# A decoder step's feed-forward: TensorE's loop written out, three banks for the down products, output turned chunk by chunk, and out and up weights split a stage ahead

**Trace summary.** One profiled execution on the slowest core, in us unless ns is written; L12 is line 12 of the kernel. 1 busy time (PEld: TensorE's weight loads), 2 busy tenths in 40 slices (PEclk: granted clock), 3 DMA queues, 4 the chain that ended last, 5 costly groups with the idle time before them and its releaser, 6 DMA issues. The chain is left out here.

```text
span 2445.8 us, 32469 instructions
## 1 busy us (share of the span) xinstructions
PE 2173.7 (89%) x12936; PEld 1828.0 (75%) x12936; DVE 1068.1 (44%) x1987; ACT 500.1 (20%) x954; POOL 456.9 (19%) x174
## 2 busy tenths in 40 slices
PE   5599898789997679997899997969999999999996
PEld 3388687333334369996788886969999999999995
DVE  1756065556552316665111114254445434444544
ACT  2332065243432101111111001022111111011010
POOL 0202011024453022111111002103221222122120
PEclk9799989699998779998999998989999999999998
DMA  7211154100014231111423222112111111111101
GB/s 268 78 44 59 36 175 152 44 1 1 1 35 148 85 129 53 43 39 44 112 78 103 77 88 102 43 39 69 35 52 51 34 53 35 53 35 52 51 18 72
DMA packets 136003, 164.55 MB, mean 67 GB/s; under 512 B 11202, under 2 KB 108227, under 8 KB 131316
## 3 DMA queue, kind: packets, MB, share of 16 engines
q1 hardware_dynamic: 125574, 110.13, 14.8%
q0 software_dynamic: 7552, 48.16, 5.7%
q10 hardware_dynamic: 2768, 4.70, 0.5%
HBM read 149.38 MB, written 17.87 MB: 68 GB/s over the span
## 5 line engine op out<-in xcount | busy, mean ns | idle before, releaser
L242 PE MATMUL psall<-hT,ring_short 128*128 128x344 f32 x1536 | 500.6, 326 | 31.6 <-DVE work_short L302 11.9
L244 PE MATMUL psall<-hT,ring_short 128*128 128x344 f32 x1536 | 494.3, 322 | 0.0
L243 PE MATMUL psall<-work_short,ring_short 128*128 128x344 f32 x1296 | 417.6, 322 | 0.0
L237 POOL TENSOR_TENSOR ring_short<-ring,ring_short 128x2048 fp32r<-128x2048 f32 (+3 forms) x49 | 201.3, 4108 | 1039.7 <-DVE ring_short L232 1023.5
L242 PEld LDWEIGHTS psall<-hT,ring_short 128*128 128x128 f32 x1536 | 292.4, 190 | 33.2 <-issue 19.6
L244 PEld LDWEIGHTS psall<-hT,ring_short 128*128 128x128 f32 x1536 | 292.1, 190 | 0.0
L243 PEld LDWEIGHTS psall<-work_short,ring_short 128*128 128x128 f32 x1296 | 246.6, 190 | 0.6
L2727 DVE SCALAR_TENSOR_TENSOR xT<-psall,mod,xT 128x344 f32<-128x344 f32 (+1 forms) x264 | 151.3, 573 | 129.4 <-PE psall L244 126.4
L242 PE MATMUL psall<-work_short,work_short 128*128 128x344 f32 x480 | 160.9, 335 | 0.0
L1113 POOL TENSOR_TENSOR ring<-ring 128x1024 f32<-128x1024 f32 x50 | 120.8, 2415 | 208.7 <-ACT ring L1256 158.5
L243 PE MATMUL psall<-xT_short,ring_short 128*128 128x344 f32 x480 | 155.1, 323 | 0.0
(11 more groups left out here) (385 smaller groups left out, 3837.7 us busy)
## 6 DMA issues: line engine op xcount, KB each, us to landing
ring<-in_ada_w SPq DMA_DIRECT2D x24, 1024.0 KB, 6.5
ring<-in_w_up SPq DMA_DIRECT2D x44, 512.0 KB, 5.1
ring<-in_w_in SPq DMA_DIRECT2D x20, 512.0 KB, 4.0
work<-in_w_down SPq DMA_DIRECT2D x10, 1024.0 KB, 5.0
x_spill<-xT SPq DMA_DIRECT2D x1, 4128.0 KB, 17.3
xT<-x_spill SPq DMA_DIRECT2D x1, 4128.0 KB, 15.4
work<-in_x_prompt ACTq DMA_DIRECT2D x1, 4096.0 KB
work<-in_w_in SPq DMA_DIRECT2D x8, 512.0 KB, 5.1
```

Of the source, the lines that this page charges most:

```text
L237: return eng.tensor_tensor(lo, src, hi, ALU.subtract)
L242: pe.matmul(out, w[0], x[0], start=first, stop=False)
L243: pe.matmul(out, w[0], x[1], start=False, stop=False)
L244: return pe.matmul(out, w[1], x[0], start=False, stop=last)
```

**Starting point.**

- time, median of 3 runs: 2451.02 us (2441.14 to 2451.17)
- time of the profiled execution: 2447.62 us, span 2445.8 us
- TensorE busy (matmul): 2173.7 us, 89%
- VectorE, ScalarE, GpSimd busy: 1068.1, 500.1, 456.9 us
- out projection: its first matmul: 1504.7 us after the start
- root of the second norm (ScalarE) ends: 1616.4 us
- feed-forward: first up product: 1634.8 us
- last down result added into x: 2416.9 us

**Computes.**

```python
D_MODEL, SEQ, DEC_BATCH, D_FF, CONV_W = 1024, 1024, 8, 2816, 3
...
    mix = sigmoid(parts[12]) * (o_nsa @ w_br_nsa) + sigmoid(parts[13]) * (o_hg @ w_br_hg)
    x = x + g1[:, None, :] * (mix @ w_out)
    h2 = modulate(rms_norm(x, norm_ffn), sh2, sc2)
    f_out, conv_new = conv_ffn(h2, w_up, conv_w, conv_b, w_down, conv_buf0)
    x = x + g2[:, None, :] * f_out
...
def conv_ffn(h, w_up, conv_w, conv_b, w_down, buf):
    t = h.shape[1]
    u, v = jnp.split(h @ w_up, 2, axis=-1)
    u_ext = jnp.concatenate([buf.astype(u.dtype), u], axis=1)
    y = conv_b
    for j in range(CONV_W):
        y = y + conv_w[j] * u_ext[:, j:j + t]
    return (jax.nn.silu(y) * v) @ w_down, u_ext[:, -(CONV_W - 1):]
```

**Patch.**

- `OutWeights` takes the first two tiles of `w_out` into `stage_mix`: loaded once its seventh tile is done, cut by VectorE between its last two tiles, low parts by GpSimd. `UpWeights` tile 0 is loaded, cut (by ScalarE) and its low part made in the out projection.
- The last tile of the second norm is squared, summed and rooted by chunks; logarithm and exponential use one table.
- In the feed-forward the states are turned behind the first tile. TensorE's loop over the groups is written out; the other engines keep theirs. The down products use three banks (2, 6 and 7), one for each chunk; bank 2 is also that of u's third chunk.
- The last group of down products runs chunk by chunk (tokens 640 to 1031, then 128 to 639, then 0 to 127), with two banks; the tails' turns and the output's turns stand between its products, and ScalarE copies them out. `hidden_piece` makes the hidden values of the last tile in pieces between the additions of the group before. `stage_output` goes away.

The diff, cut to its core; what it removes and is left out here stands in the listing above.

```diff
--- before.py
+++ after.py
@@ -268,6 +268,32 @@
...
+    def square_last(self, act, added):
+
+        for c in range(3):
+            cols = slice(c * CH, (c + 1) * CH)
+            act.wait_ge(added, 3 * KT - 2 + c)
+            act.activation(self.sq[1][:, cols], self.s.xT[:, KT - 1, cols], ACT.Square).then_inc(self.squared, 1)
+
+    def sum_last(self, pe):
+
+        for c in range(3):
+            pe.wait_ge(self.squared, KT + c)
+            pe.matmul(self.s.ps[self.banks[c]][:, 0:CH], self.s.ones[:, :], self.sq[1][:, c * CH:(c + 1) * CH],
+                      start=False, stop=True).then_inc(self.summed, 1)
+
+    def root_by_chunks(self, act):
+
+        s = self.s
+        act.preload_act_table_set("natural_log_exp_and_others")
+        for c in range(3):
+            cols = slice(c * CH, (c + 1) * CH)
+            act.wait_ge(self.summed, KT + c)
+            s.act_chain.link(act, act.activation(self.logs[:, cols], s.ps[self.banks[c]][:, 0:CH], ACT.Ln,
+                                                 bias=s.eps[:, 0:1], scale=1.0 / D))
+            act.activation(self.rstd[:, cols], self.logs[:, cols], ACT.Exp, scale=-0.5).then_inc(self.rstd_ready, 1)
+        act.wait_ge(self.rstd_ready, 3)
@@ -2165,7 +2191,29 @@
...
+class OutWeights:
...
+    def load(self, sp, n):
+        sp.dma_start(self.raw[n % 2], self.w[:, :, n * P:(n + 1) * P]).then_inc(self.loaded[n % 2], 16)
+
+    def take_high(self, v, n):
+        v.wait_ge(self.loaded[n % 2], 16 * (n // 2 + 1))
+        high(v, self.hi[n % 2], self.raw[n % 2]).then_inc(self.cut, 1)
+
+    def take_low(self, pool, n):
+        pool.wait_ge(self.cut, n + 1)
+        low(pool, self.lo[n % 2], self.raw[n % 2], self.hi[n % 2]).then_inc(self.split, 1)
+
+
+def stage_mix(nc, s, T, gate_weights, out_weights):
 
 
 
...
+            sp.wait_ge(product_done, 12 * (KT - 1))
+            for n in range(2):
+                out_weights.load(sp, n)
...
+            for n in range(2):
+                out_weights.take_low(pool, n)
@@ -2321,22 +2375,21 @@
...
-            for h in range(2):
-                body(KT - 2 + h, h, 0, False)
+            body(KT - 2, 0, 0, False)
+            for n in range(2):
+                out_weights.take_high(v, n)
+            body(KT - 1, 1, 0, False)
@@ -2344,13 +2397,12 @@
...
-            for n in range(2):
-                sp.dma_start(raw[n], w[:, :, n * P:(n + 1) * P]).then_inc(loaded[n], 16)
             sp.dma_start(s.xT[:, :, :], T["x_spill"]).then_inc(x_in, 16)
+            up_weights.load(sp, 0, 0)
@@ -2359,8 +2411,9 @@
...
-                pool.wait_ge(cut, n + 1)
-                low(pool, w_lo[n % 2], raw[n % 2], w_hi[n % 2]).then_inc(split, 1)
+                if n >= 2:
+                    weights.take_low(pool, n)
+            up_weights.take_low(pool, 0, 0)
@@ -2389,27 +2442,26 @@
...
-            norm.sum(pe, KT - 1)
+            norm.sum_last(pe)
...
-            for n in range(KT):
+            for n in range(KT - 1):
                 act.wait_ge(added, 3 * n + 3)
                 norm.square(act, n)
-            norm.root(act)
+
+            act.wait_ge(up_weights.loaded[0], 32)
+            act.wait_ge(made, 3 * (KT - 1))
+            act.activation(up_weights.split[0][0], up_weights.raw[0], ACT.Copy).then_inc(up_weights.cut, 1)
+            norm.square_last(act, added)
+            norm.root_by_chunks(act)
...
+    def take_low(self, pool, f, h):
+        pool.wait_ge(self.cut, f + 1)
+        low(pool, self.split[h][1], self.raw[h], self.split[h][0]).then_inc(self.low_made, 1)
...
+    DOWN = (2, 6, 7)
...
+    chunks = ((5 * P, TOK - 5 * P), (P, 4 * P), (0, P))
+    halves = [(t, half) for t in (5, 6, 7, 8, 1, 2, 3, 4, 0) for half in range(2)]
...
+    DONE = 24 * (GR - 1)
...
-        body(GR, 1, False, True)
...
+            for i in range(0, 2 * TT, 2):
+                t = halves[i][0]
+                sp.wait_ge(y_copied, i + 2)
+                dst = T["y_prompt"][0, t * P:(t + 1) * P] if t < TT else T["y_sample"][:, 0]
+                sp.dma_start(dst, y_out[t][0:rows_of(t), :]).then_inc(sent, 16)
+            sp.wait_ge(y_last, 1)
+            sp.dma_start(T["y_prompt"][0, 0:P, D // 2:D], y_out[0][:, D // 2:D]).then_inc(sent, 16)
@@ -2555,12 +2625,13 @@
...
+
+            def turn_states():
...
+                        turn_states()
...
+                                wait(pe, added, 24 * (g - 1))
...
-                            pe.wait_ge(added, 24 * (g - 1) + 3 * n + c + 1)
+                            if n == 0 and c == 0 and up:
+                                pe.wait_ge(u_read, 6 * g + 7)
+                                pe.wait_ge(copied, 1)
+                            wait(pe, added, 24 * (g - 1) + 3 * n + c)
                             for e in range(2):
-                                last = product(pe, s.ps[6 + (3 * n + c) % 2][:, 0:CH], [w[:, e, n * P:(n + 1) * P] for w in weights],
+                                last = product(pe, s.ps[DOWN[c]][:, 0:CH], [w[:, e, n * P:(n + 1) * P] for w in wd],
                                                (aH[1 - par][:, e, cols], aL[1 - par][:, e, cols]), e == 0, e == 1)
                             last.then_inc(d_made, 1)
...
-            groups(pe, body)
...
+            body(0, 0, True, False)
+            for g in range(1, GR):
+                body(g, g % 2, True, True)
+
...
+            def turn_half(i):
+                t, half = halves[i]
...
+                if t == TT:
+                    pe.wait_ge(dec_made, 1)
+                for j in range(4):
+                    last = pe.transpose(s.ps[i % 6][0:rows_of(t), j * P:(j + 1) * P],
+                                        x[:, 4 * half + j, t * P:t * P + rows_of(t)], s.ident[:, :])
+                last.then_inc(y_turned, 1)
+
+            pe.wait_ge(dn_split, GR)
+            pe.wait_ge(a_ready, 2 * GR)
+            for c, (at, m) in enumerate(chunks):
+                cols = slice(at, at + m)
+                for n in range(KT):
+                    i = KT * c + n
+                    pe.wait_ge(added, DONE + i + 1)
+                    for e in range(2):
+                        last = product(pe, s.ps[6 + i % 2][:, 0:m], [w[:, e, n * P:(n + 1) * P] for w in wd_last],
+                                       (aH[0][:, e, cols], aL[0][:, e, cols]), e == 0, e == 1)
+                    last.then_inc(d_made, 1)
+                    if c == 0 and n < 6:
+                        turn_tails(n)
+                    if c > 0:
+                        pe.wait_ge(added, DONE + 2 + KT * c)
+                        turn_half(i - KT)
+            pe.wait_ge(added, DONE + 2 + 2 * KT + 4)
+            turn_half(2 * TT)
+            pe.wait_ge(added, DONE + 2 + 3 * KT)
+            turn_half(2 * TT + 1)
@@ -2645,6 +2753,16 @@
...
+            for g in range((FT + 3) // 4):
+                n = min(4, FT - 4 * g) * P
+                act.wait_ge(turned, g + 2)
+                act.activation(rows[0:NB + 2, 512 * g:512 * g + n], s.ps[g][0:NB + 2, 0:n], ACT.Copy).then_inc(copied, 1)
+            for i, (t, half) in enumerate(halves[:-1]):
+                act.wait_ge(y_turned, i + 1)
+                act.activation(y_out[t][0:rows_of(t), half * 512:(half + 1) * 512], s.ps[i % 6][0:rows_of(t), :],
+                               ACT.Copy).then_inc(y_copied, 1)
+            act.wait_ge(y_copied, 2 * TT + 1)
+            act.dma_start(T["y_prompt"][0, 0:P, 0:D // 2], y_out[0][:, 0:D // 2]).then_inc(sent, 16)
@@ -2658,16 +2776,16 @@
...
-
             v.sem_inc(v_read, 1)
             v.sem_inc(conv_v, 1)
             v.sem_inc(added, 2)
-            cut_up(0, 0, 1)
             norm.scale_and_take_low(v)
+
+            def take_states():
@@ -2697,6 +2815,23 @@
...
+            def hidden_piece(n, f, h, par):
+
+                whole, hi, lo = (t[par][:, h, :] for t in (a, aH, aL))
+                if n < 3:
+                    cols = slice(n * CH, (n + 1) * CH)
+                    wait(v, silu_done if n == 0 else None, f + 1 if n == 0 else 0)
+                    v.wait_ge(v_made, 3 * f + n + 1)
+                    v.tensor_tensor(whole[:, cols], y[:, cols], s.ps[3 + n][:, 0:CH], ALU.mult).then_inc(v_read, 1)
+                elif n == 3:
+                    v.wait_ge(v_read, 3 * f + 4)
+                    ch.link(v, high(v, hi, whole))
+                elif n < 7:
+                    cols = slice((n - 4) * CH, (n - 3) * CH)
+                    last = low(v, lo[:, cols], whole[:, cols], hi[:, cols])
+                    if n == 6:
+                        last.then_inc(a_ready, 1)
...
                     cut_up(2 * g + 1, 1, g + 1)
...
                 if up:
+                    if not down:
+                        take_states()
...
                             m = CH if c < 2 else CH - NB
-                            ps = s.ps[6 + (3 * n + c) % 2]
+                            ps = s.ps[DOWN[c]]
...
-                if up:
+                        if not more:
```

(127 more changed lines are left out.)

**Outcome.** New time over old: 0.9716, so faster.

The kernel after takes 2378.55 us (2377.15 to 2382.91, 4 runs), the kernel before 2450.18 us in the same runs: a ratio of 0.9716, interval 0.9691 to 0.9741, 72 us faster. The forecast was 2395 us, in a range of 2378 to 2416 us: the time lies 0.55 us above its lower end. The profiled execution of after took 2379.12 us, with a span of 2376.6 us, 69.2 us shorter than that of before.

The account below looks back on a forecast made before the run. TensorE was taken to bound the kernel where the change acts, with savings at its stops: 6 + 11 + 15 + 7 + 17 = 56 us, so 2451 - 56 = 2395 us, range 2378 to 2416 us.

Parts of the forecast that it names:

- The loop: TensorE's loop over the feed-forward groups: two stops of 3.5 us for issue where an iteration ends; written out, 7 us saved.
- The fear that straight code would stop too: Written-out TensorE code: a 3.5 us stop in each of 20 later tiles, 70 us lost, 2465 us; slower: chance 0.02.
- Out weights: Out projection's start: TensorE idles 13.2 us; weights split a stage earlier leave about 7 us, 6 us saved.
- Feed-forward start: Before the first up product: states' turn, up weights' cut and 4.5 us VectorE step leave the path; 14 us saved, 3 paid back.
- Banks: Down products: every third chunk waits 0.2 us for VectorE with two banks; three banks save 15 us over ten groups.
- End: Last group and output: the 4.3 us wait before the last group vanishes, 13 us saved after the last down result; 17 us.

**Why the prediction was right, and which of its terms were too small.**

The main cause of the 72 us is that TensorE, which sets the time from the out projection on, stopped less often, at five kinds of places; no single one carries the result: by the traces 69.2 us, of which 25.6 us lie in the groups of the feed-forward, 15.7 us in the end, 14.5 us ahead of the first up product, 8.9 us ahead of the first out product and 4.5 us ahead of the changed stages. Putting one part back at a time into the kernel after (2378.55 us) cost:

| part put back | measured | forecast for it |
|---|---|---|
| TensorE's loop over the groups | 17 us (15 in the trace) | 7 |
| two banks for the down products | 15 us (13 in the trace) | 15 |
| the end: group, turns and output stage one after the other | 13 us | 13 |
| first up tile's split and the states' turns at the stage's start | 13 us | 11, with the norm by chunks |
| first out tiles' split at the stage's start | 10 us | 6 |

They sum to 68 us; with the 4.5 us that the hidden pieces took off the wait before the last group, which was not undone, that is 72 us. So the parts come near the whole, but this doesn't show that they give nothing back to each other: the medians carry some microseconds of scatter, the norm's last tile by chunks (about 2 us in the trace) was not undone either, and what the loop put back costs includes time ahead of the changed stages.

**The stops were read rightly.** The forecast went from TensorE's gaps, and in the trace of after every gap that it named is gone or shorter. It put the sum at 56 us; measured were 72 us. So the places were right and their sum was a fifth too low. That the time still lies in the range, by 0.55 us, is partly luck, as two of the four runs (2377.15 and 2377.99 us) lie below it.

**The loop was sized at less than half; this is the step that failed most.** The forecast counted two stops of 3.5 us, 7 us in all. First, the stretch behind each stop was left out: TensorE's granted clock was 1.00 up to the stop, 0.66 in the five microseconds behind it and 1.00 again five microseconds later, and the next 288 matmuls took 46.9 us in place of 45.3 us. Two stops thus cost 7.4 + 3.2 = 10.6 us, just what writing out the loop alone took off this stretch (755.5 to 745.0 us). The kernel before by windows, around its first stop (length, busy, granted clock, DMA share, GB/s):

```profile
1955.00:1959.00 4.00, 4.00 (x26) 1.00 0.02 4
1959.00:1963.00 4.00, 0.60 (x4) 1.00 0.58 161
1963.00:1968.00 5.00, 4.86 (x21) 0.66 0.22 88
1968.00:1973.00 5.00, 5.00 (x34) 1.00 0.00 0
```

The levels are 2.4 GHz at 1.00 and 1.2 GHz at 0.50, and 0.66 is a mean of the two. The Trainium skill, "TensorE: Matmul & The Clock Gate", section "Loop structure matters more than you think", says that the loop nest decides whether matmuls stay at full clock; the trace agrees: where the loop stopped the clock fell behind it, and with the loop alone written out every 288 matmuls took 45.3 us. Second, the number of stops is not a constant of the loop: two in four turns in the kernel before, four in four when the loop was put back into the kernel after; the four runs of that kernel scatter over 16 us, where those of after scatter over 6.

What the stop is: from 1958 to 1963 us, around the first stop of the kernel before (1959.3 to 1963.1 us), its instruction queue q8 moved 2 packets. Ahead of the turn at 1820.8 us, which cost nothing, the same queue shows none from 1810 to 1821 us, only another instruction queue shows one. The two views:

```profile
q8 instruction: 2, 0.03, 3.8%
```

```profile
q14 instruction: 1, 0.01, 0.3%
```

The same holds for all turns. Within ten microseconds around each of the six stops, two in the kernel before and four in the one with the loop put back, q8 moved 3 packets. In the kernel before it moved none from 1800 to 1955 us and none from 2225 to 2380 us, and in these two stretches lie the two turns that cost nothing (1820.8 and 2247.3 us). In both kernels with the loop written out it moved one packet every 15 to 25 us, never two within five, and nothing stopped. The load of the next down weights is no rival: it begins at the turn at 1820.8 us too, and it stayed when the loop alone was written out.

From 1630 to 2330 us the same queue moved 27 packets in the kernel before, 43 in the kernel after with its loop put back, and 35 in both kernels with the loop written out. A loop that fetches more than straight code does fetches again what it had. The Trainium skill, "Runtime: NRT & Kernel Launch", section "Instruction fetch mechanics", states that a taken branch to code outside the window held must wait for a fetch, and that crossing a block in straight code is mostly hidden; the counts and the missing stops of straight code agree, with 3.7 us lost at a stop of before and 2.0 to 2.3 us at those of the other. The traces don't tie a given packet to TensorE, so the fetch as the stop's cause is supported, not proved. The fear that straight code would stop too did not come true: there is no such stop in the written-out groups.

**Before the change's stages, 4.5 us came that nobody asked for.** In the attention stage, whose code the change doesn't touch, the clock fell after a short pause near 472 us: for some ten microseconds in both profiles with TensorE's loop (0.54 and 0.50 from 475 to 485 us in before; 0.83 from 460 to 500 us), for about five in the six without it (0.70 from 475 to 480 us in after; 0.96 from 460 to 500 us). With the loop written out alone, 2.9 us of its gain lay ahead of the first out product. That a loop a millisecond later has this effect has no mechanism in any trace here; it may be chance in eight profiles. It stays open.

**Out weights: 6 us forecast, 8.9 us in the trace, 10 us by the runs.** The forecast left about 7 us from the stage's start to its first product. In before VectorE's lows of mix ran beside GpSimd, three in 10.0 us. With GpSimd not yet at work two of them took 2.4 us, so the first product came 2.5 us after the stage's start.

**Feed-forward start: 14 - 3 forecast, 14.5 - 1.7 in the trace.** The forecast took the states' turns, the cut of the up weights and a VectorE step of 4.5 us off the path (14 us) and paid 3 us back for the turns between two tiles. The turns of the states took 1.5 us there, and the first four tiles with them 1.7 us more than before, not 3 us; these turns are 16 columns wide and were priced by turns of 128. The 4.5 us step falls to 0.2 us once GpSimd's low of the up weights is done earlier, and comes back with it. The Trainium skill, "SBUF — State Buffer", section "SBUF: two separate sides", says that a VectorE instruction with two SBUF inputs and a GpSimd one that reads SBUF exclude each other; the trace agrees, 4.49 us beside GpSimd against 0.22 us without.

**Banks: 15 us forecast, 12.7 us in the trace, 15 us by the runs.** The wait was read rightly, and with two banks alone put back it stands in the trace again (14.1 us in 71 waits). An ordinary group fell by 1.27 us, where the forecast had 1.5 and eight waits of 0.2 us would make 1.6.

**End: 13 + 4.3 us forecast; 12.2 us in the traces and 13 us by the runs for the end alone, 4.5 us for the wait before the last group.** TensorE's 4.4 us at the barrier, its 3.2 us of waits for the two output buffers and its 1.5 us of waits around the tails' turns left. The turns still take TensorE's time, 0.38 us behind each 0.70 us of products of 128 columns, but their copies and stores now run beside products: from the last down result to the end it is 5.2 us, in before 29. The wait before the last group had a slower stretch behind it too, as the loop's stops had: the group's 144 matmuls took 26.6 us in before, at a granted clock of 0.66 in their first five microseconds, and 25.1 us with the end put back and the hidden pieces kept. The forecast had no term for these 1.5 us. The 2.1 us that are left of the 15.7 us from the last group on are no gain of the change for certain: the kernel before with its loop alone written out was 2.2 us shorter there too.

**What to carry over.**

When a kernel is bound by TensorE, list its gaps stage by stage and add to each the slower matmuls behind it, by the time of the same work at full clock. A loop on TensorE whose body is long can stop at its turns; look for "issue" at the turn, and try it written out. At a stage's start ask which splits and loads could have been done one stage earlier on an idle engine, and give the products one bank more than a pair where the trace shows TensorE waiting for the engine that reads them.

**What was not expected of the hardware.**

- The same loop stopped at two of four turns in one kernel (3.7 us lost at each) and at all four in another (2.0 to 2.3 us).
- An instruction queue moved 3 packets around each of these stops and none around the two turns that cost nothing.
- The runs of a kernel with TensorE's loop spread over 10 to 17 us (four to seven runs each; 2442.5 to 2459.83 us before), those of the kernels without it over 3 to 8 us (four runs each).
- 22 transposes of 16 columns took 1.52 us, 12 of 128 columns 1.50 us.
